# The begin of a hybrid decoder layer: other queues and another order for the first loads, turns and products

## The edit

x tiles 1 to 7 are issued right behind the weight row on SyncE's queue. Slabs 0 and 1 are issued by ScalarE, behind the norm of tile 0 and behind the copies of tile 0. On ScalarE the rounding of slab 0 stands ahead of the copies of tile 1 and the norms of tiles 2 and 3, and the norm of tile 4 ahead of the copies of tile 3. VectorE follows that order and copies the parameters after the last tile. TensorE does the first half of slab 1 right behind that of slab 0, and the parameters and the turns of tiles 5, 6 and 7 after both.

```diff
--- before.py
+++ after.py
@@ -274,16 +274,9 @@
             sp.dma_start(self.x[:, t, :], x_rows[:, t, :]).then_inc(self.x_arrived[t], 16)
 
         x(0)
-        x(1)
         sp.dma_start(self.wrow[:], a["mix_norm_pre"][0].partition_broadcast(P)).then_inc(s["wrow"], 16)
-        x(2)
-        x(3)
-        self.slabs.load(sp, 0)
-        x(4)
-        x(5)
-        self.slabs.load(sp, 1)
-        x(6)
-        x(7)
+        for t in range(1, NT):
+            x(t)
         self.slabs.load(sp, 2)
         w8 = a["w_in"][0][:, DIN - 2 * NH:DIN].rearrange("(kt p) c -> p kt c", p=P)
         sp.dma_start(self.raw8[:], w8).then_inc(s["gate_in"], 16)
@@ -457,10 +450,10 @@
         for t in range(4):
             self.pe_turn(pe, t)
         self.pe_turned(pe, "g", 0, 0, False, 4)
+        self.pe_turned(pe, "g", 1, 0, False)
         self.pe_params(pe)
-        self.pe_turn(pe, 5)
-        self.pe_turned(pe, "g", 1, 0, False, 6)
-        self.pe_turn(pe, 7)
+        for t in range(5, NT):
+            self.pe_turn(pe, t)
         self.pe_turned(pe, "g", 0, 1, True)
         self.pe_turned(pe, "g", 1, 1, True)
         for m in range(2, 3 * NH):
@@ -667,15 +660,17 @@
         act.wait_ge(s["made"], 3)
         k.table(act, ACT.Sqrt)
         self.act_norm(act, 0)
+        slabs.load(act, 0)
         self.act_norm(act, 1)
         self.act_x(act, 0)
+        slabs.load(act, 1)
+        slabs.round(act, 0, m_)
+        self.act_x(act, 1)
         self.act_norm(act, 2)
-        self.act_x(act, 1)
         self.act_norm(act, 3)
-        slabs.round(act, 0, m_)
         self.act_x(act, 2)
+        self.act_norm(act, 4)
         self.act_x(act, 3)
-        self.act_norm(act, 4)
         slabs.round(act, 1, m_)
         self.act_norm(act, 5)
         self.act_x(act, 4)
@@ -889,22 +884,22 @@
         self.dve_x(dve, 0)
         self.dve_x(dve, 1)
         self.dve_lo(dve, 0)
+        slabs.remainder(dve, 0)
+        self.dve_lo(dve, 1)
         self.dve_x(dve, 2)
-        self.dve_lo(dve, 1)
         self.dve_x(dve, 3)
-        slabs.remainder(dve, 0)
         self.dve_lo(dve, 2)
+        self.dve_x(dve, 4)
         self.dve_lo(dve, 3)
-        self.dve_x(dve, 4)
         slabs.remainder(dve, 1)
         self.dve_x(dve, 5)
         self.dve_lo(dve, 4)
-        self.dve_params(dve)
         self.dve_x(dve, 6)
         self.dve_lo(dve, 5)
         self.dve_x(dve, 7)
         self.dve_lo(dve, 6)
         self.dve_lo(dve, 7)
+        self.dve_params(dve)
         self.dve_bounds(dve)
         slabs.remainder(dve, 2)
         self.dve_conv(dve, 0)
```

## The computation

```python
SEQ = D_MODEL = 1024

def rms_norm(x, w):
    xf = x.astype(jnp.float32)
    y = xf * lax.rsqrt(jnp.mean(xf * xf, axis=-1, keepdims=True) + EPS)
    return (y * w.astype(jnp.float32)).astype(x.dtype)

def hybrid_mixer(h, w_in, ...):
    proj = h @ w_in
    ...
    qkv = jax.nn.silu(causal_dwconv(gqkv, gdn_conv))
    ...

def reference(x, p, mix_norm_pre, ..., w_in, ...):
    ...
        h = rms_norm(x, mix_norm_pre[i])
        mix = hybrid_mixer(h, w_in[i], ...)
        x = x + rms_norm(mix, mix_norm_post[i])
    ...
```

## Baseline

| what | value |
|---|---|
| time, median of 3 runs | 1457.54 us (1456.99 to 1459.79) |
| the profiled execution: time | 1458.11 us |
| the profiled execution: span | 1456.4 us |
| TensorE busy over the span | 1418.6 us, 97% |
| VectorE, ScalarE busy | 1030.5 us, 704.1 us |
| the chain that ended last: share of TensorE | 93% |
| TensorE busy, 0 to 9.6 us | 0 us |
| TensorE busy, 9.6 to 22 us | 7.59 us |
| TensorE busy, 36 to 60 us | 22.93 of 24 us |
| TensorE busy, 60 to 90 us | 30.00 of 30 us |
| TensorE waiting for scaled tiles, 0 to 90 us | 12.2 us, 3 times |
| TensorE waiting for `h_lo`, 0 to 90 us | 3.4 us, 2 times |

### Its profile

The page is one execution under the profiler, slowest core; times in us unless marked ns, Lnnn a source line. Parts: engine busy times, 40 slices in busy tenths (PEclk is TensorE's granted clock), DMA queues, the critical chain, the costliest instruction groups (busy, mean ns, idle before and its releaser), DMA issues.

```text
span 1456.4 us, 19613 instructions
## 1 busy us (share of the span) xinstructions
PE 1418.6 (97%) x7167; PEld 1191.3 (82%) x7167; DVE 1030.5 (71%) x1512; ACT 704.1 (48%) x1297; POOL 232.1 (16%) x242
## 2 busy tenths in 40 slices
PE   6999999999999999999999999999999999999996
PEld 5877888878878999888888888888888888888885
DVE  5666445643118998357897999999999686677566
ACT  5432456422226888347674443444445444454434
POOL 3000001000008777010000000000000244310010
PEclk9999999999997999999999999999999999999998
DMA  8563414544713333545442334335326766424222
GB/s 222 80 106 44 44 53 129 159 109 101 165 45 99 112 101 91 188 145 160 148 133 81 105 112 154 107 116 174 116 82 237 253 188 199 129 77 139 81 99 102
DMA packets 156318, 181.52 MB, mean 125 GB/s; under 512 B 21240, under 2 KB 96190, under 8 KB 156222
## 3 DMA queue, kind: packets, MB, share of 16 engines
q1 hardware_dynamic: 155968, 180.16, 42.7%
q10 hardware_dynamic: 254, 0.10, 0.0%
HBM read 130.95 MB, written 49.28 MB: 124 GB/s over the span
## 4 chain that ended last, share of the span: by engine, by line
PE 93%; DVE 3%; ACT 1%; DMA 1%; issue 1%; SPq 0%; POOL 0%; DVEq 0%; ACTq 0%; POOLq 0%
PE psum L2273 10%; PE psum L2274 10%; PE psum L2275 10%; PE psum L563 5%; PE psum L565 5%; PE psum L564 5%; PE psum L1207 4%; PE psum L2212 4%; PE psum L2214 4%; PE psum L2213 4%; PE psum L2185 4%; PE psum L2187 4%; PE psum L2186 4%; PE psum L618 3%; PE psum L620 3%; PE psum L619 3%
## 5 line engine op out<-in xcount | busy, mean ns | idle before, releaser
L148 DVE TENSOR_TENSOR w_wlo<-w_raw,w_whi 128x1024 fp32r<-128x1024 f32 x70 | 93.8, 1340 | 253.8 <-ACT w_whi L142 253.7
L2273 PE MATMUL psum<-m_hi,w_whi 128*128 128x512 f32 x416 | 162.4, 390 | 1.5 <-issue 0.7
L142 ACT ACTIVATE w_whi<-w_raw 128x1024 fp32r<-128x1024 f32 x70 | 74.0, 1057 | 184.2 <-PE psum L2187 85.4
L2275 PE MATMUL psum<-m_hi,w_wlo 128*128 128x512 f32 x416 | 161.9, 389 | 0.0
L2274 PE MATMUL psum<-m_lo,w_whi 128*128 128x512 f32 x416 | 161.8, 389 | 0.0
L563 PE MATMUL psum<-h_hi,w_whi 128*128 128x512 f32 x320 | 127.0, 397 | 3.4 <-DVE h_lo L834 3.4
L565 PE MATMUL psum<-h_hi,w_wlo 128*128 128x512 f32 x320 | 125.6, 393 | 0.0
L564 PE MATMUL psum<-h_lo,w_whi 128*128 128x512 f32 x320 | 125.6, 392 | 0.0
L2212 PE MATMUL psum<-w_whi,g_slot 128*128 128x512 f32 x308 | 120.1, 390 | 0.6 <-DVE w_wlo L2989 0.6
L2213 PE MATMUL psum<-w_wlo,g_slot 128*128 128x512 f32 x308 | 119.8, 389 | 0.0
L2214 PE MATMUL psum<-w_whi,g_slot 128*128 128x512 f32 x308 | 119.8, 389 | 0.0
(11 more groups left out here) (374 smaller groups left out, 3460.7 us busy)
## 6 DMA issues: line engine op xcount, KB each, us to landing
w_raw<-in_w_up SPq DMA_DIRECT2D x39, 512.0 KB, 3.9
w_raw<-in_w_in SPq DMA_DIRECT2D x36, 512.0 KB, 6.5
s_rows<-pair_work SPq DMA_DIRECT2D x11, 1024.0 KB, 4.1
w_raw<-s_rows SPq DMA_DIRECT2D x44, 256.0 KB, 2.7
g_rows<-pair_work SPq DMA_DIRECT2D x18, 512.0 KB, 2.7
w_raw<-g_rows SPq DMA_DIRECT2D x33, 256.0 KB, 3.1
w_raw<-in_w_out SPq DMA_DIRECT2D x16, 512.0 KB, 4.4
mixed_home<-in_w_down SPq DMA_DIRECT2D x32, 256.0 KB, 3.4
```

Of the source, the lines that this page charges most:

```text
L2273: pe.matmul(out, wh[:, part], hi(kt), start=(start and kt == 0), stop=False)
L2275: ins = pe.matmul(out, wl[:, part], hi(kt), start=False, stop=(stop and kt == KT // 2 - 1))
```

## A guess before measuring

TensorE was taken to bound the kernel. 9.4 + 5.7 + 5.1 + 2.1 + 1.1 = 23.4 us against 18.7, with the start at 22 to 23 us, made 5 us worse: 1462.5 us, 8 times in 10 between 1459 and 1468.5.

## Measured

Slower: a run takes 1.1% more time than it did.

The changed kernel takes 1473.82 us (median of 4 runs, 1471.3 to 1478.36) against 1458.66 us of the kernel before (4 runs, 1456.99 to 1460.64). The ratio is 1.0109, 95% interval 1.0095 to 1.0124: about 15 us slower. The profiled execution took 1472.69 us, its span is 1471.0 us against 1456.4.

What follows compares the result with a forecast made beforehand.

Steps and rivals of the forecast that it cites:

- the loss between the two products: From first product's start to second half's product: 23.4 us against 18.7 before, so 4.7 us worse from an equal start.
- the start of the first product: At the kernel's begin: gains and losses put TensorE's first product at 22 to 23 us, against 22.11 before.
- the moved rounding: On ScalarE at the begin: slab 0's rounding now precedes the norms of tiles 2 and 3, a loss without its own size.
- the slab's own queue: Slab 0's transfer at the begin: own queue and earlier weight row gain; before, issued at 3.33 us, waited for until 17.85.
- The wait itself: Before the second half's product: from the turn of tile 5 to tile 7 scaled, 5.1 us, no longer filled by slab 1's product.
- up to the turn of tile 5: From the first product's start: 9.4 us for first product, turn of tile 4 and parameters, plus 5.7 for the product moved ahead.
- from the turn of tile 7 to the product: Ahead of the second half's product: 2.1 us as before, plus 1.1 us for the parameters' copies.
- the 1.1 us put down: Second half's product needs the parameters' bank, whose copies (0.22 us each) now follow VectorE's last remainder: 1.1 us more.
- The case made for a faster kernel: Slab 0 lands by 11 us, first product near 18.5, tile 7's norm sooner: 1456.5 us or less; faster by over 0.2%: 0.06.
- TensorE bounds the kernel: Whole kernel: TensorE is busy for 97% of the span, so a loss at the begin comes out at the end nearly whole.

## Review

### Why the prediction was wrong

The change made the kernel 15 us slower (1458.66 to 1473.82 us); 1462.5 us was predicted, in a range up to 1468.5. The direction was right, and the loss between the two products was too, in part by luck; the start of the first product failed, and the clock was missing.

**The main cause, the step that failed: the start of the first product, which was put "at 22 to 23 us".** It came at 30.53 us against 22.11 before, 8.4 us later. ScalarE works in the order written. The change puts the rounding of slab 0 ahead of the copies of tile 1 and the norms of tiles 2 and 3, and the slab was not there: ScalarE stood idle for 8.54 us, until 19.34, and did those three steps only afterwards. The prediction named the moved rounding as a cost, but not the wait in front of it: it booked the slab's own queue, with an earlier weight row, as a gain that would make up for most of the costs. ScalarE was done with the copies of tile 0 before 11 us, and from then on waited. The prediction had the row that spoke against this: issued at 3.33 us, the slab was waited for until 17.85 in the kernel before, 14.5 us. Issued at 6.16 in the changed kernel, with the tiles in flight, it was waited for until 19.34, 13.2 us.

The experiments show where the 8.4 us come from. In the kernel before, with this rounding alone moved ahead of the norm of tile 2, the copies of tile 1 and the norm of tile 3, the first product started at 27.37 us (5.3 later) and the kernel took 1462.75 us against 1456.81. With all of the change's orders but the old transfers it started at 29.29. From this rounding to the first product it is 11.19 us in the changed kernel and 5.66 us with the rounding alone put back behind the norm of tile 3: 5.5 us for its place. In the kernel before it was 4.26 us (17.85 to 22.11). The 1.4 us between 4.26 and 5.66 fit the other step moved forward, tile 4: its norm takes 1.4 us of ScalarE ahead of the copies of tile 3, and its scaling stands ahead of the remainder of tile 3 on VectorE; this was not run alone. The slab being rounded 1.5 us later (19.34 against 17.85) is the rest, 5.5 + 1.4 + 1.5 = 8.4; with the old transfers put back 1.2 of it went away, so that is the part of the new queues, read from one trace of each.

**The transfers.** That the slab had a queue of its own did not bring it sooner. The DMA view of the changed kernel, 0 to 60 us in 40 slices of 1.5 us, and two of its issue lines (size, median us to landing):

```profile
DMA  0799999999999988999610699200000000000000
GB/s 0 158 344 274 383 398 413 393 386 392 349 260 213 128 124 128 116 95 203 173 55 1 95 179 317 100 8 0 0 0 0 5 0 0 11 0 0 0 0 0
...
x_tiles<-in_x SPq DMA_DIRECT2D x8, 512.0 KB, 8.7
...
w_raw<-in_w_in ACTq DMA_DIRECT2D x2, 512.0 KB, 13.8
```

The DMA engines are 90% busy or more from 3 to 21 us, at near 390 GB/s from 6 to 15 us, and slab 0, slab 1 and the tiles share that. From issue to use slab 0 took 13.2 us on its own queue and 14.5 on the shared one, issued 2.8 us later and used 1.5 us later. The Trainium skill, "DMA: Bandwidth & Descriptors", section "Queues, rings and completion order", says that each DMA engine serves the queues with work in turn, and that ScalarE's queue has no DMA engine of its own. The trace fits that: the slab was not there sooner.

**The term that came out: the loss between the first product and the second half's, "4.7 us worse from an equal start".** The order of TensorE puts the second slab's product ahead of the turns of tiles 5 to 7, so nothing covers the wait for tile 7. From the first product to the second half's it took 23.5 us, predicted 23.4, against 18.7 before. The wait itself was sized right: from the turn of tile 5 to that of tile 7 it was 5.15 us (5.1 predicted). That the whole is right to 0.1 us is luck: up to the turn of tile 5 it took 14.6 us and not 15.1, and from the turn of tile 7 to the product 3.8 and not 3.2. There the parameters' copies cost less than the 1.1 us put down (the last remainder ends at 53.56 us, the product starts at 54.06), but the turn of tile 7 ran at the lower clock, 1.97 us against 1.03. With TensorE's order alone put back, and the parameters' copies with it, this distance was 18.8 us and the time 1466.64 us, 7.2 less than the changed kernel's.

**The missing term: the clock.** The prediction took TensorE's work after the wait at full speed. In the changed kernel TensorE had 1.97 us of work in the 7 us before the second half's product, the granted clock was 0.53 in the next 6 us, nearly all of it at the lower of its levels (1.2 GHz), and twelve matmuls started 0.43 us apart instead of 0.23: 2.4 us, beside the 0.9 of the slow turn, which is in the 4.8 us above. With the norm of tile 7 and the parameters' copies early, TensorE's waits there shrank from 3.23 and 1.86 us to 0.20 and 2.10, the clock stayed full at this place, and the kernel took 1468.18 us, the start being as late as in the changed kernel. The waits alone do not foretell the clock: with the rounding of slab 0 put back as well, the same two waits were followed by six slow matmuls. The Trainium skill, "TensorE: Matmul & The Clock Gate", section "Part 1: The HAM clock gate", gives start-to-start times of 426.7 ns cold and 215.7 ns warm for 512 columns. This trace agrees on the first (0.43 us) and shows slightly more for the second (0.23).

**The sum.** 8.4 + 4.8 + 2.4 = 15.6 us, the lag of the same instruction at 89 us being 15.8; 1.1 came back where a later stretch at the lower clock was shorter in the changed kernel; the spans differ by 14.6. With the rounding put back and tile 7 and the parameters early the kernel took 1462.15 us: the two terms are separate and nearly add. What stays above the kernel before is the rest of the start, 25.12 against 22.11 us, 1.6 us more from there to the second half's product (20.3 against 18.7), and six slow matmuls in the execution traced.

The case made for a faster kernel needed slab 0 by 11 us; issued by ScalarE it was waited for until 19.3 us or later in every run. That TensorE bounds the kernel, so that a loss at the begin comes out at the end nearly whole, held: 14.6 of 15.6 us.

### What to carry to other kernels

An instruction that waits for a transfer holds all that is written behind it on its engine (8.54 us of ScalarE here), so before moving one forward, read from the trace when its transfer has landed, not when it is issued; with the DMA engines 90% busy, a queue of its own did not bring the slab sooner here. Where the bounding engine has one piece of work that needs nothing new, place it so that it covers the longest wait, not ahead of it. And allow for slow matmuls behind a new gap of TensorE, sized from rows at the lower clock: waits of 3.23 and 1.86 us brought twelve of them in the changed kernel, a wait of 2.10 us none in one kernel and six in another, and one of 1.07 us none in three kernels.

### What the runs showed of the hardware that was not expected

- The landing of one and the same transfer moves between executions of kernels that issue it alike. Slab 0, issued by ScalarE near 6.1 to 6.2 us, was waited for until 19.34, 19.31, 19.46 and 19.55 us in four kernels, and until 22.64 in the one with only the rounding put back. Why was not found.
- The same wait does not always bring the clock down. A wait of 2.10 us ahead of the second half's product left the matmuls 0.23 us apart in one kernel (start at 49.54 us), and 0.43 us apart for six of them in another (start at 45.41 us). TensorE's instructions ahead of it are the same in both, but not their times: the first product started at 30.50 us in the one and at 25.12 in the other.
- The granted clock in the profile does not show every slow stretch. In the kernel before it reads 1.00 from 22 to 28 us, and in the changed kernel from 28 to 34 us, while the first twelve matmuls of the first product start 0.43 us apart in both. At the begin the distance of the starts is to be read, not the clock.
